# Trunk of two layers on one core: the hand-over from each residual stage to the next RMSNorm and its first matmuls, rearranged

**Profiler page.** One profiled execution on the slowest core, in us unless ns is written; L12 is line 12 of the kernel. 1 busy time (PEld: TensorE's weight loads), 2 busy tenths in 40 slices (PEclk: granted clock), 3 DMA queues, 4 the chain that ended last, 5 costly groups with the idle time before them and its releaser, 6 DMA issues.

```text
span 1835.5 us, 23460 instructions
## 1 busy us (share of the span) xinstructions
PE 1782.4 (97%) x9265; PEld 1485.9 (81%) x9265; DVE 1142.3 (62%) x1735; ACT 619.7 (34%) x823; POOL 94.3 (5%) x164
## 2 busy tenths in 40 slices
PE   9999999999998999999999999999999999999996
PEld 5888888878645788888887888888878989899996
DVE  5578667875885657766787577333346446665554
ACT  4322123233575332212223322122223323444442
POOL 0001001020120001100010000000000000000000
PEclk8999999999999999999999999999999999999998
DMA  9465555652000235555555253332222222244542
GB/s 385 170 193 179 168 183 185 187 170 85 31 24 24 92 112 187 180 186 168 190 182 171 91 188 133 99 108 91 76 89 90 69 72 92 103 148 166 190 169 95
DMA packets 49040, 253.36 MB, mean 138 GB/s; under 512 B 5568, under 2 KB 7104, under 8 KB 32576
## 3 DMA queue, kind: packets, MB, share of 16 engines
q1 hardware_dynamic: 30384, 184.10, 29.2%
q0 software_dynamic: 18576, 68.17, 11.6%
HBM read 251.20 MB, written 1.05 MB: 137 GB/s over the span
## 4 chain that ended last, share of the span: by engine, by line
PE 89%; DVE 4%; ACT 4%; issue 1%; DMA 1%; SPq 0%; ACTq 0%; DVEq 0%
PE ps L491 28%; PE ps L493 27%; PE ps L492 27%; DVE w_lo L1326 2%; ACT w_hi L1002 1%; PE ps L870 1%; PE ps L899 1%; PE ps L521 1%; PE ps L720 0%; DVE t_ring L1382 0%; PE ps L734 0%; PE ps L546 0%; PE ps L706 0%; PE ps L896 0%; DVE hn_lo L1389 0%
## 5 line engine op out<-in xcount | busy, mean ns | idle before, releaser
L491 PE MATMUL ps<-hn_hi,w_hi 128*128 128x512 f32 (+2 forms) x1784 | 644.6, 361 | 11.7 <-DVE hn_lo L1389 6.0
L493 PE MATMUL ps<-hn_hi,w_lo 128*128 128x512 f32 (+2 forms) x1784 | 637.9, 358 | 0.0
L492 PE MATMUL ps<-hn_lo,w_hi 128*128 128x512 f32 (+2 forms) x1784 | 637.9, 358 | 0.0
L1326 DVE TENSOR_TENSOR w_lo<-raw,w_hi 128x2048 fp32r<-128x2048 f32 (+2 forms) x184 | 377.0, 2049 | 346.5 <-ACT w_hi L1002 346.3
L1002 ACT ACTIVATE w_hi<-raw 128x2048 fp32r<-128x2048 f32 (+2 forms) x184 | 316.5, 1720 | 730.7 <-PE ps L493 726.3
L491 PEld LDWEIGHTS ps<-hn_hi,w_hi 128*128 128x128 f32 (+1 forms) x1784 | 337.4, 189 | 70.6 <-DVE hn_lo L1389 8.0
L493 PEld LDWEIGHTS ps<-hn_hi,w_lo 128*128 128x128 f32 (+1 forms) x1784 | 337.3, 189 | 49.9 <-issue 0.6
L492 PEld LDWEIGHTS ps<-hn_lo,w_hi 128*128 128x128 f32 (+1 forms) x1784 | 337.5, 189 | 47.9 <-issue 0.5
L491 PE MATMUL ps<-a_hi,w_hi 128*128 128x512 f32 (+1 forms) x704 | 255.5, 363 | 3.3 <-DVE a_lo L1456 1.7
L492 PE MATMUL ps<-a_lo,w_hi 128*128 128x512 f32 (+1 forms) x704 | 255.2, 362 | 0.0
L493 PE MATMUL ps<-a_hi,w_lo 128*128 128x512 f32 (+1 forms) x704 | 255.2, 362 | 0.0
(11 more groups left out here) (215 smaller groups left out, 1301.4 us busy)
## 6 DMA issues: line engine op xcount, KB each, us to landing
raw<-in_w_up SPq DMA_DIRECT2D x88, 1024.0 KB, 4.9
mod_raw<-in_mod_w POOLq DMA_DIRECT2D x128, 512.0 KB, 3.9
raw<-in_w_downA SPq DMA_DIRECT2D x32, 768.0 KB, 4.3
raw<-in_w_downB SPq DMA_DIRECT2D x32, 640.0 KB, 3.9
raw<-in_w_od_in SPq DMA_DIRECT2D x16, 1024.0 KB, 4.9
mod_raw<-in_mod_first SPq DMA_DIRECT2D x8, 1024.0 KB, 10.3
raw<-in_w_ev_in SPq DMA_DIRECT2D x7, 1024.0 KB, 5.0
raw<-in_w_ev_out SPq DMA_DIRECT2D x4, 1024.0 KB, 5.0
```

The lines of the kernel that those rows point to most:

```text
L491: pe.matmul(o, lh, rh, start=first, stop=False)
L492: pe.matmul(o, lh, rl, start=False, stop=False)
L493: return pe.matmul(o, ll, rh, start=False, stop=last)
L1326: dve.tensor_tensor(w_lo[:, u0 % 2, 0:n], raw[:, u0 % 2, 0:n], w_hi[:, u0 % 2, 0:n], ALU.subtract).then_inc(lo_made, 1)
```

**Timings so far.**

| | before |
|---|---|
| time, median of three runs | 1836.74 us (1835.44 to 1838.95) |
| span of the profiled execution | 1835.5 us |
| TensorE busy | 1782.4 us, 97% |
| VectorE busy | 1142.3 us, 62% |
| ScalarE busy | 619.7 us, 34% |
| chain that ended last | TensorE 89%, VectorE 4%, ScalarE 4% |
| unread matmuls (L546) | 120, 24 at each of norms 1 to 5 |

**Reference program.**

```python
def rmsnorm(x, g):
    xf = x.astype(jnp.float32)
    y = xf * lax.rsqrt(jnp.mean(xf * xf, axis=-1, keepdims=True) + EPS)
    return (y * g.astype(jnp.float32)).astype(x.dtype)
...
def modulate(x, shift, scale):
    return x * (1 + scale) + shift
...
def ffn_half(x, mods, g, w_gu, w_d):
    shift, scale, gate = mods
    h = modulate(rmsnorm(x, g), shift, scale) @ w_gu
    hg, hu = jnp.split(h, 2, axis=-1)
    return x + 0.5 * gate * ((jax.nn.silu(hg) * hu) @ w_d)
```

**Modification.**

- Squares: VectorE now sums six of the eight squares (tiles 0 to 5). TensorE adds `acc`, then tile 6's square, then tile 7's square directly to the sums, and each sum now has 128 columns (the ones matrix instead of one column of it). Where both streams run, the square of tile 7 is made and handed over in two halves, by stream.
- Broadcast: the diagonal matrix and its VectorE operation are gone. TensorE multiplies each block's inverse column, repeated 128 times as the stationary operand, with the identity, one matmul for each block of 128 tokens; in norms 1 to 3 the first stream's part lies in another PSUM bank half and is signalled alone.
- Late unit: its `w_hi` and `w_lo` are made in quarters, one before the last squares, one before the root, and the others behind the root or between the tiles.
- Tiles pass between VectorE and ScalarE by stream of 256 tokens; the second tile's scaling comes behind the first tile's rest.
- The scale vector is prepared and the table of `Sqrt` is loaded ahead of the norm.
- `keep_busy` runs 4 matmuls behind the broadcast, instead of 24 in three places; the first units alternate over four tiles instead of five.

The core of the diff (new semaphores left out):

```diff
...
         LATE_UNIT = {1: U["ev_in"] + 1, 2: U["f1upA"] + 1, 3: U["f2upA"] + 1, 4: U["od_in"], 5: U["f3upA"] + 1, 6: NU}
-        ADDS = KT - 2
-        BUSY = {n: (6, 7, 11) for n in range(1, 6)}
+        ADDS = KT - 3
+        BUSY = {n: 4 for n in range(1, 6)}
+        TILE6_DONE = {2: 2, 5: 6}
+        LATENT7_DONE = {1: 1, 2: 3, 3: 4, 4: 5}
+        STREAM_AT = [KT * sum(w // LAT for w in W[:n]) for n in range(len(W))]
+        def stream_done(n, k, s):
+            return STREAM_AT[n] + k * (W[n] // LAT) + s + 1
+        QUARTER = UNIT // 4
+        LATE_QUARTERS = {n: (0, 1, 2, 3) if n == 4 else (0, 2, 1, 3) for n in range(1, 6)}
+        SPLIT_SPREAD = (1, 2, 3)
+        def spread_place(n, s):
+            return ps[:, 6 if s == 1 and n in SPLIT_SPREAD else 7, s * LAT:(s + 1) * LAT]
+        def late_done(n, i):
+            return 3 * (n - 1) + i + 1
+        def late_place(n, i):
+            q = LATE_QUARTERS[n][i]
+            return LATE_UNIT[n] % 2, slice(q * QUARTER, (q + 1) * QUARTER)
         STEP_TILE = ((2, 3, 0, 1), (3, 2, 1, 0))
...
                     pe.matmul(ps[:, bank(u, 1), :], w_hi[:, u % 2, 0:P], w_hi[:, u % 2, 0:TOK], start=True, stop=True)
+            def token_sums(n, squares, i, start, stop):
+                return pe.matmul(ps[:, 6, i * P:(i + 1) * P], squares[:, i * P:(i + 1) * P], ones, start=start, stop=stop,
+                                 skip_group_check=True)
             def norm_sums(n):
+                blocks = range(W[n] // P)
+                half = len(blocks) // 2 if n in LATENT7_DONE else 0
                 pe.wait_ge(sq_added, ADDS * (n + 1))
+                for i in blocks:
+                    token_sums(n, acc, i, i == 0, False)
+                pe.wait_ge(sq_made, KT * n + KT - 1)
+                for i in blocks:
+                    token_sums(n, sq[:, 0, :], i, False, False)
+                if half:
+                    pe.wait_ge(sq_half, n)
+                    for i in range(half):
+                        token_sums(n, sq[:, 1, :], i, False, True)
                 pe.wait_ge(sq_made, KT * (n + 1))
-                for i in range(W[n] // P):
-                    pe.matmul(ps[:, 6, i:i + 1], acc[:, i * P:(i + 1) * P], ones[:, 0:1], start=True, stop=False)
-                    last = pe.matmul(ps[:, 6, i:i + 1], sq[:, 1, i * P:(i + 1) * P], ones[:, 0:1], start=False, stop=True)
+                for i in blocks[half:]:
+                    last = token_sums(n, sq[:, 1, :], i, False, True)
                 last.then_inc(norm_mm, 1)
...
                 pe.wait_ge(rstd_made, n + 1)
-                pe.matmul(ps[:, 7, 0:W[n]], ones, rstd[:, 0:W[n]], start=True, stop=True).then_inc(rstd_mm, 1)
+                blocks = W[n] // P
+                for i in range(blocks):
+                    at = i * P % LAT
+                    last = pe.matmul(spread_place(n, i * P // LAT)[:, at:at + P], inv[:, 1, i:i + 1].to_broadcast([P, P]),
+                                     ident, start=True, stop=True)
+                    if n in SPLIT_SPREAD and 2 * (i + 1) == blocks:
+                        last.then_inc(rstd_half, 1)
+                last.then_inc(rstd_mm, 1)
             def norm(n):
-                if n in BUSY:
-                    keep_busy(n, BUSY[n][0])
                 norm_sums(n)
-                if n in BUSY:
-                    keep_busy(n, BUSY[n][1])
                 norm_spread(n)
                 if n in BUSY:
-                    keep_busy(n, BUSY[n][2])
+                    keep_busy(n, BUSY[n])
             def hn_ready(n):
...
             def side(w):
-                return 5 if w == TOK else 2
+                return 4 if w == TOK else 2
             def first_units(u0, n, w):
...
                         ready(k)
-                    if k == 0:
-                        begin(u0 + j)
+                    if (j, k) == (0, 0):
+                        begin(u0)
+                    if (j, k) == (1, 0):
+                        pe.wait_ge(late_lo, late_done(n, 1))
+                        pe.wait_ge(unit_evac, u0)
+                    if (j, k) == (1, KT // 2):
+                        pe.wait_ge(lo_made, u0 + 2)
                     for b in range(2):
...
                         last.then_inc(unit_mm, 1)
-                    if n == 0 and j == 0 and k + 1 < KT:
-                        block_columns(k + 1)
             def start_units(u):
...
                     head(u, 0, SIZE[u])
-            def norm_root(n):
-                act.preload_act_table(ACT.Sqrt)
-                norm_sqrt(n)
+            def late_head(n, i):
+                slot, part = late_place(n, i)
+                if i == 0:
+                    u = LATE_UNIT[n]
+                    act.wait_ge(unit_in[slot], 16 * (u // 2 + 1))
+                    act.wait_ge(unit_mm, u - 1)
+                act.activation(w_hi[:, slot, part], raw[:, slot, part], ACT.Copy)\
+                    .then_inc(late_hi if i < 3 else hi_made, 1)
             def norm_sqrt(n):
...
                 act.wait_ge(norm_mm, n + 1)
-                act.activation(inv[:, 0, 0:w // P], ps[:, 6, 0:w // P], ACT.Sqrt, bias=eps[:], scale=1.0 / D)\
+                sums = ps[:, 6, 0:w].rearrange("p (i c) -> p i c", c=P)[:, :, 0:1]
+                act.activation(inv[:, 0, 0:w // P].unsqueeze(2), sums, ACT.Sqrt, bias=eps[:], scale=1.0 / D)\
                     .then_inc(sd_made, 1)
             def norm_head(n, k):
-                act.wait_ge(t_made, KT * n + k + 1)
                 for s in streams(W[n]):
-                    last = act.activation(hn_hi[:, k, tokens(s)], t_ring[:, k % 2, tokens(s)], ACT.Identity,
-                                          bias=modT[:, 3 * n, k, s:s + 1])
-                last.then_inc(hn_hi_made, 1)
+                    act.wait_ge(t_made, stream_done(n, k, s))
+                    act.activation(hn_hi[:, k, tokens(s)], t_ring[:, k % 2, tokens(s)], ACT.Identity,
+                                   bias=modT[:, 3 * n, k, s:s + 1]).then_inc(hn_hi_made, 1)
             def norm_heads(n):
...
             def norm(n):
-                norm_root(n)
-                head_of(LATE_UNIT[n])
                 if n < 6:
+                    late_head(n, 1)
+                norm_sqrt(n)
+                if n < 6:
+                    late_head(n, 2)
+                    late_head(n, 3)
                     norm_heads(n)
+            def end_squares(n, tile6_waits):
+                w = W[n]
+                if n < 6:
+                    late_head(n, 0)
+                if tile6_waits:
+                    act.wait_ge(res_part, TILE6_DONE[n])
+                    square_tile(n, KT - 2, 0, w)
+                if n in LATENT7_DONE:
+                    act.wait_ge(res_part, LATENT7_DONE[n])
+                    act.activation(sq[:, 1, tokens(0)], xT[:, KT - 1, tokens(0)], ACT.Square).then_inc(sq_half, 1)
+                    act.wait_ge(unit_evac, LATE_UNIT[n] - 1)
+                    act.activation(sq[:, 1, tokens(1)], xT[:, KT - 1, tokens(1)], ACT.Square).then_inc(sq_made, 1)
+                else:
+                    act.wait_ge(unit_evac, LATE_UNIT[n] - 1 if n < 6 else NU)
+                    square_tile(n, KT - 1, 0, w)
             def square_tile(n, d0, r, w):
...
                                 head_of(down + j + 2 * r + 2)
-                            if part == "B":
+                            if part == "B" and end and j == 1:
+                                end_squares(n + 1, False)
+                            elif part == "B":
                                 act.wait_ge(unit_evac, down + j + 2 * r + 1)
                                 square_tile(n + 1, j, r, w)
+                    if part == "B":
+                        act.preload_act_table(ACT.Sqrt)
                     pairs(act, KT // 2, down_pair, part == "B")
...
                 act.activation(hn_hi[:, c, :], gact[:, c % 2, :], ACT.Copy).then_inc(ln_hi, 1)
-            for i in range(4):
+            act.preload_act_table(ACT.Sqrt)
+            for i in range(3):
                 u = U["ev_out"] + i
-                if i < 3:
-                    head_of(u + 2)
+                head_of(u + 2)
                 act.wait_ge(unit_evac, u + 1)
...
                     square_tile(2, 2 * i + b, 0, TOK)
+            end_squares(2, True)
             norm(2)
...
                                ACT.Copy).then_inc(hz_hi, 1)
-            for i in range(4):
+            act.preload_act_table(ACT.Sqrt)
+            for i in range(3):
                 u = U["od_out"] + i
-                if i < 3:
-                    head_of(u + 2)
+                head_of(u + 2)
                 act.wait_ge(unit_evac, u + 1)
...
                     square_tile(5, 2 * i + b, 0, LAT)
+            end_squares(5, True)
             norm(5)
...
             def add_square(n, d0, r, w):
-                if isinstance(r, int) and d0 + 2 * r in (0, KT - 1):
+                if isinstance(r, int) and d0 + 2 * r in (0, KT - 2, KT - 1):
```

(65 more changed lines are left out.)

**Estimate beforehand.** TensorE bounds the kernel and only the gaps at the norms move: 4.2 us at each of norms 1 to 4, 3.5 at norm 5, 1.8 at norm 6, together 22, counted as 21, giving 1815.5 us, range 1808 to 1825.

**Outcome.** Run time went down by 1.7%.

| | before | after |
|---|---|---|
| time, median (range), four runs each | 1837.18 us (1835.44 to 1838.95) | 1806.43 us (1805.73 to 1808.92) |
| ratio, 95% interval | | 0.9833 (0.9821 to 0.9845) |
| span of the profiled execution | 1835.5 us | 1804.0 us |
| TensorE busy | 1782.4 us | 1754.0 us |
| mean granted clock | 0.986 | 0.994 |

The change takes 30.75 us off.

What follows compares the result with a forecast made beforehand.

Steps and rivals of the forecast that it cites:

- the microsecond taken off for stores: Whole kernel: the norms together give 22 us, of which 21 are counted, because the end waits partly on stores.
- reciprocal to scaling: Norm 1: diagonal, `w_hi` wait and whole `w_lo`, 3.8 us, give way to broadcast and a quarter `w_lo`: 2.7 us.
- first tile's scaling to its `hn_lo`: Norm 1: second tile's scaling ahead of the first rest goes, 0.8 us; hand-over by stream takes another 0.5.
- root sooner: Norm 1: six unread matmuls ahead of the sums go, four more sums come in; root starts some 0.5 us sooner.
- the same 4.2 us: Norms 1 to 4: each gap shorter by norm 1's 4.5 us less 0.3 for the clock.
- the clock term: Behind each norm: less filling may cost clock, 1.2 us if a dip falls on real matmuls; 0.3 taken off.
- The risk: Behind norms 1 to 5: half clock for some 8 us of real matmuls; with delayed tiles 1841 us; slower 0.03.

**Why the prediction was too small.**

**Main cause.** The kernel got 30.75 us faster (1837.18 to 1806.43) because the hand-over at each norm became shorter: 24.3 us in the gaps of norms 1 to 5 (from the last matmul of a stage to the first of the next), 1.7 at norm 6, and 5.6 in the stages behind the gaps. The largest part is that the `w_hi` and `w_lo` of the late unit (the second weight unit of the next stage) no longer stand between the root and the first scaling. With these two operations put back whole behind the root the kernel took 1829.68 us, 23.3 us more; with the same edit and 18 unread matmuls a norm to hold the clock it took 1820.09 us. So some 14 us are chain, and some 9 us are clock that the longer gap would lose at the low fill of the new kernel (4 unread matmuls a norm). With the token sums held until the last square it took 1817.46 us, 11.0 us more. These parts overlap and don't add up.

**What the forecast missed.** The forecast counted 21 us, and the two profiled executions are 31.5 us apart. Of the 10.5 us between, 5.6 are the stages behind the gaps, which the sum put at nothing, 2.4 norm 2, some 1.5 norms 1, 3, 4 and 5 together, and 1.0 the microsecond taken off for stores.

**Right in the main: what bounds it.** The prediction took the gap between two stages' matmuls as what moves, and the unread matmuls in it as mere filling. 26.0 of the 31.5 us are gaps. The kernel before with only the unread matmuls cut from 24 to 4 a norm took 1841.69 us, 5 us more, at the same gaps to 0.4 us: the gain is not that of the 28.4 us by which TensorE's busy time fell.

**Nearly right: norm 1, one term by luck.** It forecast a gap shorter by 4.5 us, and it was 4.9 (11.01 to 6.14): reciprocal to scaling 3.0 for a forecast 2.7, first tile's scaling to its `hn_lo` 0.9 for 1.3, root sooner 1.0 for 0.5. The last term came from six unread matmuls that go and four more sums that come in, and neither is on the chain. In the kernel before with the unread matmuls cut to four, none of them ahead of the sums, the sums still started 1.7 us behind the stage's last matmul (397.51 for 395.78; with the six 396.78 for 395.06). And the sums that don't need the last square run while it is made, so the root starts 1.3 us behind that square in place of 2.1. Norm 3 gave 4.7, norm 4 4.3, norm 5 3.7, norm 6 1.7 for a forecast 4.2, 4.2, 3.5 and 1.8.

**Failed: norm 1 stood for norm 2.** Norm 2 was counted with the same 4.2 us and gave 6.6. The reciprocal starts 4.1 us behind the stage's last matmul, where it was 6.8: 2.7 us, and norm 1 gave 1.0. Before, its sums ran at half clock, 3.1 us in place of 1.8. Its output unit also handed over tiles 6 and 7 together, so the last square ended 2.9 us behind the stage (2.3 after), and the addition of tile 6's square another 0.2 us later. All of this stood in the trace of before.

**Failed: the stages behind the gaps were put at nothing.** The first two weight units behind a norm take turns tile by tile, over four tiles in place of five; the prediction's sum has no term for it and gives no reason. With five put back the kernel took 1811.71 us, 5.3 us more, 3.7 of it in the stages behind norms 1 to 3: TensorE had waited 1.07, 0.85 and 0.85 us there for the first unit's banks, a wait that the trace showed before the change.

**Failed: the clock term.** 0.3 us a norm was taken off because less fill might bring the clock down on real matmuls, and one more microsecond in all because the end waits partly on stores. Nothing was lost to the clock behind norms 1 to 3, and at norm 2 the sums' return to full clock gave 1.3 us. (The mean clock rose from 0.986 to 0.994, but about half of that lies inside the old gaps, and the mean doesn't say what it cost.) With no unread matmuls at all the changed kernel took 1807.54 us and still had full clock behind norms 1 to 3. The risk showed at a long gap: with the late unit's weights whole, so 9 us of gap with 4 unread matmuls, real matmuls started 0.43 us apart instead of 0.23. The Trainium skill, "TensorE: Matmul & The Clock Gate", section "HAM oscillation — how this bites in real kernels", describes such a case: a wait long enough between bursts lets the clock fall, and the next burst pays. The trace of that run agrees: behind an idle wait of 3.84 us the granted clock was 0.55 over 6 us, near the lower level of 1.2 GHz, and 16 matmuls ran there where 26 ran at full clock with 18 unread matmuls in the gap. Norm 6 gave 1.7 us of the forecast 1.8 in spite of the stores.

**What stays open.** Of the shorter stages, 1.2 us of the stage behind norm 4 and 0.7 of that behind norm 5 weren't isolated. In the first the granted clock fell to 0.59 at 1503 us before the change and not after it, but such a fall is back in three variants of the changed kernel (without unread matmuls, with the sums held, with five tiles), so it may be chance of one execution. In the second, before the change, TensorE waited 1.67 us for a weight unit whose transfer came late. No run took back the new broadcast or the hand-over by stream alone; with the late unit's weights whole the scaling started 4.0 us behind the reciprocal, as before the change, so the new broadcast gave nothing there by itself. Why the clock fell within norms 1 to 3 before the change, though unread matmuls filled most of these gaps, and did not in the changed kernel with whole late weights and 18 of them, isn't shown.

**What to carry to other kernels.**

Look for work that stands in a serial hand-over only because it was issued there: cut it into pieces, and put each where its engine would wait anyway. Price every instance of a repeated gap by its own rows, and give each line of a diff a place in the sum, a constant such as 5 to 4 too: it can move when a buffer comes free. In this kernel the fill could shrink where the gap did; where the gap stayed long, taking the fill away was paid by the matmuls behind it.

**What was unexpected of the hardware.**

- A sum over one column and a sum over 128 cost the same. Before, a sum of a 128-token block with one output column started 0.22 us behind the last (two instructions, 0.11 each); after, four with 128 columns took 0.88 us (394.98 to 395.86), eight instructions, also 0.11 each. The Trainium skill, "TensorE: Matmul & The Clock Gate", section "LDWEIGHTS (loading the stationary operand)", has the load's time go by the columns of the stationary operand; by its formula an estimate for the 128 columns here is 128/1.2 = 107 ns. The spacing of 0.11 us agrees with it at either width of the output.
- The clock's price stood behind the gap and not in it: in the changed kernel with whole late weights and 4 unread matmuls (its slowest execution, 1835.70 us) the stages behind norms 1 to 3 were 2.5, 1.6 and 1.3 us longer than after the change, at gaps of the same length as with 18 unread matmuls, where these stages were not longer.
